# Attention values with v stationary in two column groups and scaled probabilities moving, in a two-mixer transformer kernel

## What was changed

The probabilities are divided by their sum (and multiplied by the gate) in place in `pt`, before they are transposed: by ScalarE in the first mixer, by VectorE elsewhere. Values have v as the stationary operand, 64 columns, and `ptT` moves with 128 or 256 columns; the first head of a pair writes PSUM partitions 0 to 63 and the second 64 to 127, in turns. The output is then [channel, query] already; `value_out` splits it into the high and low part. The selected and the window branch of two heads and their compressed branch are accumulated in one PSUM tile, so the eight gated steps are ordered by pairs of heads, and both branches of a pair are valued together. Transposes of `ym` for these heads are gone; retention and convolution tiles keep theirs, and so does the merged output, which now stays in `gts`.

```diff
@@ attention, order of the work
                 for i in range(subs):
                     fill()
-                    if i == 0 and half == 0 and ahead:
-                        ahead[0].pre[1](ahead[0])
+                    if i == 0 and half == 0:
+                        if ahead:
+                            ahead[0].pre[1](ahead[0])
+                        if g < n:
+                            self.normalize(groups[g])
...
-                if g and half == 0:
+                if g and half == 0 and groups[g - 1].pairs:
                     self.values(groups[g - 1])
@@ TensorE
-    def value_group(self, group):
-        m = self.m
-        for st in group:
-            for sgm in st.segs:
-                idx = [i for i, bl in enumerate(st.blocks) if bl[0] is sgm]
-                o = st.i * 128 + sgm["t"] * 64
-                for n, i in enumerate(idx):
-                    _, _, pi, kb = st.blocks[i]
-                    self.wait_ge(st.turned[i], self.free[7], *st.vw)
-                    ins = self.e.matmul(m.ps[7][:, o:o + 64], m.ptT[st.i][:, i * P:(i + 1) * P], st.v(pi, kb),
-                                        start=n == 0, stop=n == len(idx) - 1)
-        self.then_inc(ins, group[0].valued)
+    def value_group(self, group, tk):
+
+        m, s, e = self.m, self.s, self.e
+        o, fresh = m.ps[7], group.compressed is None
+        self.wait_ge(self.free[7])
+        if not fresh:
+            j, l = group.compressed
+            self.wait_ge((s.act, ("cmppT", l)), (s.vec, ("vbd", l, 3)))
+            e.matmul(o[:, 0:S], m.vbd[:, j * P:(j + 1) * P], m.pTc[:, :], start=True, stop=False)
+        for pair in group.pairs:
+            for st in pair:
+                self.wait_ge(*[st.turned[i] for i in st.turned], *st.vw)
+            for r in range(len(pair[0].runs)):
+                for i, st in enumerate(pair):
+                    b0, n, c, pi, kb = st.runs[r]
+                    ins = e.matmul(o[64 * i:64 * i + 64, c:c + n * P], st.v(pi, kb),
+                                   m.ptT[st.i][:, st.po + b0 * P:st.po + (b0 + n) * P],
+                                   start=fresh and r == 0, stop=pair is group.pairs[-1] and r == len(st.runs) - 1)
+            fresh = False
+        self.then_inc(ins, tk)
@@ runs of a step: (first block, blocks, output column, pattern, key block)
+        st.by_act, st.po, st.halves, st.runs = False, 0, (0,), ((0, 2, 0, 0, 0), (2, 1, P, 0, 1))
...
+                st.runs = [((t + 1) * pi + kb, 1, P * t, pi, kb) for pi in range(3) for kb in range(t + 1)]
@@ ScalarE
+    def norm_part(self, st):
+        m = self.m
+        if not st.by_act:
             return
-        self.wait_ge(st.inverse, st.valued)
+        self.wait_ge(st.inverse)
         for i, sgm in enumerate(st.segs):
-            o = st.i * 128 + 64 * sgm["t"]
-            ins = self.e.activation(m.ym[:, sgm["t"], st.col:st.col + 64], m.ps[7][:, o:o + 64], ACT.Copy,
-                                    scale=st.sm[:, 6 + i:7 + i])
-        self.then_inc(ins, st.done)
+            d = m.pt[st.i][:, sgm["o"]:sgm["o"] + sgm["w"]]
+            self.then_inc(self.e.activation(d, d, ACT.Copy, scale=st.sm[:, 6 + i:7 + i]), sgm["norm"])
+
+    def value_out(self, group, tk, th, tl):
+        c = slice(group.c[0], group.c[0] + group.c[1])
+        self.wait_ge(tk)
+        self.then_inc(self.e.activation(group.out[0][:, c], self.m.ps[7][:, c], ACT.Copy), th)
@@ VectorE
+            self.wait_ge(st.gatew)
+            self.wait_ge(self.own(e.tensor_tensor(f, f, st.gate, ALU.mult), "weight"))
+        for i, sgm in enumerate(st.segs):
+            d = m.pt[st.i][:, sgm["o"]:sgm["o"] + sgm["w"]]
+            self.then_inc(e.tensor_scalar(d, d, st.sm[:, 6 + i:7 + i], None, ALU.mult), sgm["norm"])
+
+    def value_out(self, group, tk, th, tl):
+        c = slice(group.c[0], group.c[0] + group.c[1])
+        hi, lo = group.out
+        self.wait_ge(th)
+        self.then_inc(self.e.tensor_tensor(lo[:, c], self.m.ps[7][:, c], hi[:, c].bitcast(F32), ALU.subtract), tl)
@@ second mixer: transposes of ym for the three branches
-        self.x_lo[0] = self.x_lo[1] = self.turn_y((0, 1), [ends[0]], 0, "x")
-        self.x_lo[2] = self.x_lo[3] = self.turn_y((2, 3), [ends[1]], 2, "x")
         self.fill()
-        self.x_hi.clear()
-        self.x_lo[4] = self.x_lo[5] = self.turn_y((4, 5), [ends[2]], 4, "x")
...
+        yb = [groups[g].done for g in (1, 3, 6, 7, 8, 9)]
@@ first mixer: one of four transposes of two tiles gone, one halved
         def turn_wo(i):
-            after = [[ymoba, self.rt_free], [ymoba, yret.get(0)], [normed], [yret.get(1), yret.get(2)] + tok][i]
-            ytok[i] = self.turn_y(WO_TILES[i], after, 2 * i, "y1")
+            tiles = (WO_TILES[1][1:],) + WO_TILES[2:]
+            after = [[yret.get(0)], [normed], [yret.get(1), yret.get(2)]][i]
+            pos = (3, 4, 6)[i]
+            done = self.turn_y(tiles[i], after, pos, "y1")
```

More of the change, by code:

```diff
@@ L271, in __init__ @@
         self.ptT = [sb(f"ptT{i}", [P, 768]) for i in range(2)]
+        ym_at = self.top
         self.ym = sb("ym", [P, 2, D])
+        self.pTc = at("pTc", [P, S], F32, ym_at)
+        self.vbd = at("vbd", [P, S], F32, ym_at + 1024)
+        self.nh, self.nl = (at(n, [P, 2, S], F32R, ym_at + o) for n, o in (("nh", 2048), ("nl", 4096)))
+        self.dh, self.dl = (at(n, [P, 1, S], F32R, ym_at + o) for n, o in (("dh", 6144), ("dl", 7168)))
         self.small = sb("small", [P, 256])
@@ L290, in __init__ @@
         self.upad = sb("upad", [P, 2, 288])
+        self.y1h, self.y1l = (sb(n, [P, 8, S], F32R) for n in ("y1h", "y1l"))
         self.top = m0
@@ L295, in __init__ @@
         self.gts = sb("gts", [P, 2, 3, D])
+        self.fh, self.fl = (at(n, [P, 3, S], F32R, self.top + o) for n, o in (("fh", 0), ("fl", 3072)))
         self.qk.update((n, sb("T" + n, [P, 3, S])) for n in ("dq", "dk", "fq", "fk"))
@@ L376, with __init__ @@
     pass
+class Group(list):
+    def __init__(self, steps, pairs=(), out=None, c=(0, S), compressed=None):
+        super().__init__(steps)
+        self.pairs, self.out, self.c, self.compressed, self.done = pairs, out, c, compressed, None
 class Order:
@@ L954, in h_part, with attention @@
         pass
-    def attention(self, groups, fill, last, first=lambda: None):
+    def attention(self, groups, fill, last):
         n = len(groups)
@@ L988, in scores @@
         for i, st in enumerate(group):
-            st.i, st.scored = i, scored
-            st.base, st.bb = 512 * i, (4, 5) if st.wide else (4 + i,)
+            st.scored = scored
+            if st.wide:
+                st.base, st.bb = 0, (4, 5)
+            else:
+                st.i, st.base, st.bb = i, 512 * i, (4 + i,)
             st.w = [w for name in st.need[:2] for w in st.rdy[name]] + st.w
@@ L1006, in score_part, with normalize @@
         pass
+    def normalize(self, group):
+        for st in group:
+            st.inverse = self.new(self.s.vec, "inverse")
+            for sgm in st.segs:
+                sgm["norm"] = self.new(self.s.act if st.by_act else self.s.vec, "norm")
+            self.norm_part(st)
+    def norm_part(self, st):
+        pass
     def turn(self, group):
@@ L1037, in values, with pair_step @@
     def values(self, group):
-        valued = self.new(self.s.prod, "value")
-        for st in group:
[L1040 to L1047, removed]
-    def value_group(self, group):
+        tk, th, tl = self.new(self.s.prod, "value"), self.new(self.s.act, "yh"), self.new(self.s.vec, "yl")
+        for pair in group.pairs:
+            for st in pair:
+                st.vw = [w for name in st.need[2:] for w in st.rdy[name]] + st.vw
+                for half in st.halves:
+                    self.ptT_free[st.i][half] = tk
+        self.value_group(group, tk)
+        self.value_out(group, tk, th, tl)
+        self.free[7] = group.done = tl
+    def value_group(self, group, tk):
         pass
-    def value_part(self, st):
+    def value_out(self, group, tk, th, tl):
         pass
-    def pair_step(self, i, qT, kT, v, mask, col, w, vw, scale=-0.125):
+    def pair_step(self, i, qT, kT, v, mask, w, vw, scale=-0.125):
         st = Step()
@@ L1249, in first_pair @@
                 ret_pair(0)
-        self.attention([steps[0:2], steps[2:4], steps[4:6]], step_fill, first_pair)
-        ymoba = steps[-1].done
+        groups = [Group(steps[2 * j:2 * j + 2], [steps[2 * j:2 * j + 2]], (m.y1h[:, j, :], m.y1l[:, j, :])) for j in range(3)]
+        self.attention(groups, step_fill, first_pair)
         tok = conv["tok"]
@@ L1269, in conv_work @@
                     self.conv_norm(l, i)
-        ytok, yret = {}, {}
+        ytok, yret = {j: group.done for j, group in enumerate(groups)}, {}
         wo_b, wo_n = sorted((self.banks4(), self.banks4()), reverse=True), [0]
@@ L1275, in turn_wo @@
         def turn_wo(i):
-            after = [[ymoba, self.rt_free], [ymoba, yret.get(0)], [normed], [yret.get(1), yret.get(2)] + tok][i]
```

(125 more changed lines are left out.)

87 lines of the change are left out of this document (35 added, 52 removed).

## What the kernel has to compute

```
# mixer of the first block: 6 heads of width 64, causal (one key block of 256)
p   = softmax(where(causal, q @ k.T * 64**-0.5, -inf))
out = p @ v_own
mix = concat([y_ret, y_moba, y_conv]); x = x + mix @ w_out

# mixer of the second block
# nsa: 4 heads, shared k and v; three branches, gated for each head and token
y_a = g[..., 0:1] * o_cmp + g[..., 1:2] * o_sel + g[..., 2:3] * o_win
# dilated: 2 output heads, each the sum over 3 patterns with the weights of a softmax over their log sums
y_b = sum(wts * stack(outs))
# forgetting: 6 heads, scores with cq - cum_k added
y_c = softmax(q @ k.T * scale + (cq - cum_k), causal) @ v
merged = g_a * (y_a @ br_nsa) + g_b * (y_b @ br_dil) + g_c * (y_c @ br_fox)
x = x + ga2 * (merged @ w_out)
```

## Baseline

| what | value |
|---|---|
| time, median of 3 runs | 2236.97 us (2235.66 to 2237.14) |
| the profiled execution: its own time, its span | 2237.55 us, 2235.7 us |
| PE busy | 2208.3 us (99%), 10956 instructions |
| weight loads (PEld), DVE, ACT busy | 1867.3, 1523.6, 1157.1 us |
| share of the chain of waits: PE, DVE, ACT | 94%, 4%, 1% |
| share of the chain by line: values L1877, transposes L1711, scores L1857 | 1.5%, 3.8%, 1.1% |
| granted TensorE clock | 0.998 |

### Its profile

The page is one execution under the profiler, slowest core; times in us unless marked ns, Lnnn a source line. Parts: engine busy times, 40 slices in busy tenths (PEclk is TensorE's granted clock), DMA queues, the critical chain, the costliest instruction groups (busy, mean ns, idle before and its releaser), DMA issues.

```text
span 2235.7 us, 27260 instructions
## 1 busy us (share of the span) xinstructions
PE 2208.3 (99%) x10956; PEld 1867.3 (84%) x10956; DVE 1523.6 (68%) x2300; ACT 1157.1 (52%) x1802; POOL 51.6 (2%) x46
## 2 busy tenths in 40 slices
PE   8999999999999999999999999999999999999998
PEld 7888988888888988877888988888888889888887
DVE  4655975557886978857885545788678755457664
ACT  5445654444445654445445656544454455666443
POOL 0000000000000000000001000100000010001000
PEclk9999999999999999999999999999999999999999
DMA  8554455556875458766876444677768764445653
GB/s 287 193 196 150 156 171 181 177 207 230 290 271 165 147 189 290 265 225 209 280 273 189 134 147 136 198 270 276 254 227 287 268 194 147 132 151 170 235 198 123
DMA packets 250642, 462.94 MB, mean 207 GB/s; under 512 B 9798, under 2 KB 55792, under 8 KB 250388
## 3 DMA queue, kind: packets, MB, share of 16 engines
q1 hardware_dynamic: 250276, 461.04, 60.8%
q10 hardware_dynamic: 240, 0.16, 0.0%
HBM read 460.12 MB, written 1.05 MB: 206 GB/s over the span
## 4 chain that ended last, share of the span: by engine, by line
PE 94%; DVE 4%; ACT 1%; issue 0%; DMA 0%; POOL 0%; SPq 0%; DVEq 0%; POOLq 0%; ACTq 0%
PE ps L1738 19%; PE ps L1741 19%; PE ps L1739 19%; PE s L1741 7%; PE s L1738 7%; PE s L1739 7%; PE ps L1711 4%; PE ps L1877 2%; PE s L1857 1%; DVE wl L2332 1%; PE ps L1754 1%; PE ps L1752 1%; PE ps L1753 1%; PE ps L1784 1%; DVE gts L2693 1%; PE ps L1817 1%
## 5 line engine op out<-in xcount | busy, mean ns | idle before, releaser
L2332 DVE TENSOR_TENSOR wl<-raw,wh 128x1024 fp32r<-128x1024 f32 (+2 forms) x732 | 852.0, 1180 | 240.3 <-ACT wh L2054 235.2
L2054 ACT ACTIVATE wh<-raw 128x1024 fp32r<-128x1024 f32 (+2 forms) x744 | 750.5, 1027 | 474.3 <-PE ps L1741 269.6
L1738 PE MATMUL ps<-wh,xh 128*128 128x512 f32 (+3 forms) x1632 | 621.2, 381 | 1.4 <-DVE wl L2332 1.4
L1741 PE MATMUL ps<-wh,xl 128*128 128x512 f32 (+3 forms) x1632 | 610.4, 374 | 0.0
L1739 PE MATMUL ps<-wl,xh 128*128 128x512 f32 (+3 forms) x1632 | 609.7, 374 | 0.0
L1738 PEld LDWEIGHTS ps<-wh,xh 128*128 128x128 f32 x1632 | 307.1, 188 | 52.3 <-issue 5.7
L1741 PEld LDWEIGHTS ps<-wh,xl 128*128 128x128 f32 x1632 | 306.8, 188 | 47.3
L1739 PEld LDWEIGHTS ps<-wl,xh 128*128 128x128 f32 x1632 | 307.4, 188 | 44.8
L2340 DVE SCALAR_TENSOR_TENSOR acc<-raw,condT,acc 128x512 f32<-128x512 f32 x252 | 188.7, 749 | 5.1
L1738 PE MATMUL s<-wh,xh 128*128 128x512 f32 x384 | 150.2, 391 | 0.0
L1741 PE MATMUL s<-wh,xl 128*128 128x512 f32 x384 | 149.6, 390 | 0.0
(11 more groups left out here) (334 smaller groups left out, 2530.4 us busy)
## 6 DMA issues: line engine op xcount, KB each, us to landing
raw<-in_ffn_w_in SPq DMA_DIRECT2D x80, 1024.0 KB, 5.3
raw<-in_ada_w SPq DMA_DIRECT2D x72, 1024.0 KB, 6.0
raw<-in_ffn_wg SPq DMA_DIRECT2D x40, 1024.0 KB, 5.2
raw<-in_ffn_wu SPq DMA_DIRECT2D x40, 1024.0 KB, 5.3
raw<-in_ffn_wd SPq DMA_DIRECT2D x40, 1024.0 KB, 5.3
raw<-in_ffn_w_out SPq DMA_DIRECT2D x40, 1024.0 KB, 5.9
raw<-in_mix_w_in SPq DMA_DIRECT2D x28, 1024.0 KB, 5.1
raw<-in_w_in SPq DMA_DIRECT2D x28, 768.0 KB, 4.5
```

Source lines behind the costliest of these rows:

```text
L1738: e.matmul(o, X[0](kk, t), hi, start=kk == 0, stop=False)
L1741: ins = e.matmul(o, X[1](kk, t), hi, start=False, stop=kk == K - 1)
L2054: ins = self.e.activation(m.wh[j % NH][:, 0:n], m.raw[u % NR][:, k0 * w:k0 * w + n], ACT.Copy)
L2332: ins = self.e.tensor_tensor(m.wl[j % NH][:, 0:n], m.raw[u % NR][:, k0 * w:k0 * w + n], hi, ALU.subtract)
```

## Expected

TensorE was taken to bound the kernel: 12.3 (values) + 4.0 (transposes) + 1.0 (waits on `ym`) = 17 us, less 1 for tiling edges, so 2236.97 - 16 = 2221 us. The range was 2213 to 2232.

## Measured

The edit hardly moved the run time (-0.35%).

The changed kernel takes 2229.84 us (median of 7 runs, 2228.08 to 2230.7), the kernel before 2237.14 us (7 runs, 2235.66 to 2239.22). The ratio is 0.9965, 95% interval 0.9954 to 0.9977: it is faster by 0.35%, or 7.3 us. The forecast was 2221, 16 us less. The measured time lies inside the stated range of 2213 to 2232, but the gain is less than half of the forecast one.

The account below looks back on a forecast made before the run.

Parts of the forecast that it names:

- TensorE bounds the kernel, so the sum is one of its own time: Where the change acts, TensorE is busy 2208.3 of 2235.7 us and loses 2.3 us in two waits on `ym`.
- The values cost 12.3 us less, at the price of the score matmuls, which alternate over halves of the rows: Value matmuls: a pair of heads falls from 1.28 us to the scores' 0.85 us for 8 records; 12.3 us saved together.
- 1 us off for edges between tilings: New edges between tilings on TensorE were taken to cost 1 us of the saving.
- 36 transposes less, 4.0 us, and about 1 us of the waits on `ym` with them: 24 transposes go in the second mixer, 12 in the first, 0.11 us each: 4.0 us, plus about 1 us of waits.
- No wait from the scaling: Scaling on VectorE or ScalarE has one or two projection pieces of some 4 us before its transposes: no wait expected.
- Nothing else on the path: The prediction's sum holds only values, transposes, waits on `ym` and tiling edges; no other cost on TensorE's path is named.
- The strongest way to a slower kernel, column halves that don't overlap: A pair keeps 1.28 us and some 40 turns wait 0.2 us each for scaling: 2241 us; chance of slower 0.05.

## Afterwards

### Why the prediction was right in its main savings and wrong in its sum

The main cause of the small gain is the scaling of the probabilities in the first mixer. It stood in ScalarE's queue in front of the copy that frees the PSUM bank of the values. With the same scaling issued behind that copy, and VectorE's reciprocal kept early, the kernel took 2224.99 us instead of 2229.84. That is 4.9 us by the medians and 3.4 by the starts of the same instructions in the two traces, of some 9 that the prediction did not see. With the scaling left out it was 5.4 by the traces. The step that failed is the one on the added scaling: "One or two projection pieces of some 4 us stand between it and the transposes that need it, so I expect no wait".

- *TensorE bounds the kernel, so the sum is one of its own time.* Right. Its busy time is 99% of the span before and after, and with the wait of 2 x 0.93 us for a bank in the second mixer taken away, the kernel took 1.9 us less.
- *The values cost 12.3 us less, at the price of the score matmuls, which alternate over halves of the rows.* Right, and the price held for halves of the columns, for which the prediction had no row. Groups of a causal pair went from about 1.25 to 0.80 us, from start to the next instruction's start. The gated pairs of pairs went from 2.5 to 1.45, and the dilated ones from 1.25 to 0.81 and from 2.57 to 1.46. Over the 26 groups that is 12.8 us. The Trainium skill, "TensorE: Matmul & The Clock Gate", Part 3 on packing small matmuls, says that outputs in distinct column groups run at the same time and gives 2.38x for three of them, each 32 columns wide; the trace agrees, with 1.6x for two of 64 columns inside a group of eight records.
- *1 us off for edges between tilings.* Too small. The last projection matmul ahead of a value group starts 0.32 us before it where it was 0.23, and the next one behind loses another 0.03 to 0.05. Over the 20 groups, of which two have no such edge in front, that is about 2.4 us. The Trainium skill, "TensorEngine Tiling (Array Packing)", Key Properties, says that a change of tiling mode drains TensorE; the 0.09 us in front agree with that.
- *36 transposes less, 4.0 us, and about 1 us of the waits on `ym` with them.* The transposes are right: 36 at 0.11 us. In the second mixer the 24 show as 1.3 us in each layer between matched instructions. The waits on `ym` went from 2.3 to 0.5 us, 1.8 less.
- *No wait from the scaling.* Wrong. The distance to the transposes was counted, but not what stands behind the scaling in its own queue. The values waited 1.92 us in each layer for the bank (0.4 of it remains without any scaling). In layer 1 the matmuls behind the wait ran at a granted clock of 0.50, which cost 1.6 us more by matched starts. The first group has one projection piece between scores and transposes, and its transposes were held up for about 0.9 us in each layer; no run that kept the scaling took this away. With the scaling left out the kernel took 2224.67 us.
- *Nothing else on the path,* a term that the prediction put at nothing without a word. Wrong. In the second mixer the value group of one dilated step was merged into a later one. It had stood between two matmuls that share a PSUM bank, and had hidden VectorE's reading of the first. With the second matrix written to another bank the kernel took 2227.95 us, and 2.0 us less in the trace.

In sum: 12.8 of values, 3.9 of transposes and 1.8 of waits on `ym`, less 2.4 of edges, gives 16.1. That this is so near the forecast gain of 16 is partly luck: the edges were put too low by 1.4, and values and waits on `ym` by 1.3. Against it stand 3.8 (bank), 1.6 (clock) and 1.9 us (first transposes) in the first mixer and 1.9 in the second, together 9.2. That leaves 6.9 where 7.3 were measured. With the scaling behind the copy and the second matrix in a bank of its own the kernel takes 2222.28 us (2221.74 to 2226.02), close to the 2221 forecast. By the traces these two placements give back 5.6 of the 9.2 us. The strongest way to a slower kernel, column halves that don't overlap, did not come about: with the heads run strictly one after the other the longest groups went back to 2.39 us, and the kernel only to 2232.15.

The first idea of a remedy, to issue reciprocal and scaling together behind the values, gave 2231.84 us: ScalarE then idled for 3.99 us on a reciprocal that had slipped behind VectorE's rotations. So the two halves of a step on two engines had to be placed separately.

### What to carry to other kernels

When work is added to an engine that isn't the bottleneck, ask not only whether its result is ready in time, but also what stands behind it in the same queue, above all copies that free a PSUM bank for the bottleneck. When work is taken off the bottleneck, look at what it stood between: two users of one buffer that it kept apart now meet. Together they took more than half of the saving here, and most of that came back by order and a free bank, without less work.

### What the runs showed of the hardware

- Two float32 matmuls with 64 stationary columns, in two halves of the output partitions, overlap almost fully: 24 records of 128 columns in 1.46 us, where 24 took 2 x 1.28 = 2.56 us one after the other. They need not alternate strictly. With four records of one half followed by four of the other, a group took 0.81 us (0.80 alternating); with six and six 1.07 instead of 0.81, with twelve and twelve 2.39 instead of 1.46. The starts in the trace say how far it reaches; which half a record belongs to is read from their spacing. The first record of the second half starts with the first of the first half for four and four (251.64 and 251.66 us). For six and six it starts with the third (1309.70 and 1309.71), for twelve and twelve with the ninth (1332.83 and 1332.84). So in each case three records of the first half are still to start. The Trainium skill, "TensorE: Matmul & The Clock Gate", Part 3, says that matmuls keep program order in start and end. The trace differs: in the group of four and four all records of 256 columns, those of both halves, have started by 251.92 us. The first half's records of 128 columns, which the program issues before the second half's of 256, start from 252.13 on. How the engine does it, these runs don't show.
- A wait of 1.92 us in front of the values was followed by the lower clock in layer 1 (0.50 in 761 to 763 us), but not in layer 0, where the same wait of 1.92 us left it at 1.00:

```profile
265.00:267.00 2.00, 1.53 (x12) 1.22 (x13) 1.51 (x4) 2.00 (x6) 0.00 (x0) 1.00 0.88 280
```

With the second matrix in another bank, and with the heads run one after the other, the traces have the same waits and in these windows the same pair of clocks, 0.50 and 1.00. What tells the layers apart is left open; no run tried it. Where it came, the slow clock nearly doubled the price of the wait.
